# The last stage moved inside the experts' block, and the prompt compressor in two wide calls

**Profiler page.** The page is one execution under the profiler, slowest core; times in us unless marked ns, Lnnn a source line. Parts: engine busy times, 40 slices in busy tenths (PEclk is TensorE's granted clock), DMA queues, the critical chain, the costliest instruction groups (busy, mean ns, idle before and its releaser), DMA issues. The chain is left out here.

```text
span 1283.0 us, 20296 instructions
## 1 busy us (share of the span) xinstructions
PE 1065.4 (83%) x8142; PEld 799.3 (62%) x8144; DVE 514.2 (40%) x1046; ACT 337.0 (26%) x768; POOL 173.0 (13%) x209
## 2 busy tenths in 40 slices
PE   2999997999989989658899999769993699887670
PEld 2999997999856646545788888657453333332220
DVE  5433332324267767433556657424126111010106
ACT  4000001231146555222455544400111011010102
POOL 0600000500015525100110010000000111110100
PEclk7899999899969999678899999779995699898985
DMA  8122231346379998797555351076507599999945
GB/s 257 53 85 84 84 101 35 95 126 203 107 265 319 326 318 279 241 301 247 198 197 197 132 197 67 1 279 207 219 27 322 195 421 424 423 423 424 424 190 225
DMA packets 98832, 279.60 MB, mean 218 GB/s; under 512 B 17412, under 2 KB 72480, under 8 KB 87072
## 3 DMA queue, kind: packets, MB, share of 16 engines
q1 hardware_dynamic: 88896, 228.87, 50.1%
q0 software_dynamic: 6976, 42.48, 8.8%
q10 hardware_dynamic: 2880, 7.14, 1.5%
HBM read 264.21 MB, written 69.53 MB: 260 GB/s over the span
## 5 line engine op out<-in xcount | busy, mean ns | idle before, releaser
L2993 PE MATMUL ex_up_ps<-ex_w_up,ex_hT 128*64 128x512 f32 x512 | 126.9, 652 | 27.4 <-DMA ex_w_up<-in_expert_w_up 26.4
L123 PE MATMUL proj_acc<-w_in_upper,hT_upper 128*128 128x328 f32 x352 | 111.9, 318 | 13.7 <-DVE w_in_rest L117 7.0
L125 PE MATMUL proj_acc<-w_in_upper,hT_rest 128*128 128x328 f32 x352 | 110.6, 314 | 0.0
L2993 PEld LDWEIGHTS ex_up_ps<-ex_w_up,ex_hT 128*64 128x64 f32 x512 | 42.3, 149 | 100.8 <-issue 91.4
L123 PE MATMUL merge_ps<-hT_upper,merge_w_upper 128*128 128x272 f32 x256 | 76.4, 298 | 5.1 <-DVE merge_w_rest L117 5.1
L124 PE MATMUL proj_acc<-w_in_rest,hT_upper 128*128 128x328 f32 x252 | 79.8, 317 | 0.0
L123 PEld LDWEIGHTS proj_acc<-w_in_upper,hT_upper 128*128 128x128 f32 x352 | 66.9, 190 | 15.2 <-issue 14.6
L123 PE MATMUL sn_hp<-sn_xT,cmp_w_upper 128*128 128x256 f32 x256 | 76.3, 298 | 0.0
L124 PE MATMUL merge_ps<-hT_rest,merge_w_upper 128*128 128x272 f32 x256 | 75.5, 295 | 0.0
L125 PE MATMUL merge_ps<-hT_upper,merge_w_rest 128*128 128x272 f32 x256 | 75.3, 294 | 0.0
L124 PE MATMUL sn_hp<-sn_xT,cmp_w_upper 128*128 128x256 f32 x256 | 73.1, 286 | 0.0
(11 more groups left out here) (473 smaller groups left out, 2123.5 us busy)
## 6 DMA issues: line engine op xcount, KB each, us to landing
ex_w_up<-in_expert_w_up SPq DMA_DIRECT2D x32, 2048.0 KB, 29.4
ex_w_down<-in_expert_w_down SPq DMA_DIRECT2D x32, 1024.0 KB, 31.6
out_dil_sample<-in_cache_dil_w SPq DMA_DIRECT2D x8, 4088.0 KB, 28.4
sd_kv_g<-in_cache_dil_w SPq DMA_DIRECT2D x32, 512.0 KB, 8.5
w_in_chunk<-in_w_in SPq DMA_DIRECT2D x11, 1312.0 KB, 6.0
merge_w<-in_w_in SPq DMA_DIRECT2D x16, 512.0 KB, 5.2
out_dil_sample<-in_cache_dil_w SPq DMA_DIRECT2D x8, 1016.0 KB, 19.0
merge_gates_scratch<-qT_dil ACTq DMA_DIRECT2D x16, 272.0 KB, 4.5
```

The source lines that it names most:

```text
L123: pe.matmul(out, a[0], b[0], start=first, stop=False)
L125: return pe.matmul(out, a[1], b[0], start=False, stop=last)
L2993: ins = pe.matmul(up_ps[r, q, :], hT[:, q, c, r], wu[slot][:, u, c, :], start=c == 0, stop=c == KD - 1)
```

**Timings so far.**

- time, median of 3 runs: 1290.55 us (1287.32 to 1294.92)
- the profiled execution: its time, its span: 1284.85 us, 1283.0 us
- TensorE busy, share of the span: 83%
- VectorE, ScalarE, GpSimd busy: 40%, 26%, 13%
- mean granted clock of TensorE: 0.903
- the gates of `finish_rows`, first and last product: 223.7 and 345.3 us
- the last scatter of expert rows, on GpSimd: 1246.19 us, for 0.98 us
- DMA share in 1246 to 1250, 1250 to 1253, 1256 to 1260 us: 0.23, 0.00, 1.00
- the last store is issued: 1280.66 us

**Computes.**

```python
def compress_kv(k, pe, w1, w2):          # k: (b, t, 2 groups, 64), called for the keys and for the values
    ...
    blocks = jnp.concatenate([kc[:, :-1], kc[:, 1:]], axis=2) + pe[None, None, :, None, :]
    flat = blocks.transpose(0, 1, 3, 2, 4).reshape(b, n_chunk - 1, g, CMP_BLOCK * d)
    return jax.nn.gelu(flat @ w1) @ w2

def rms_norm(x, g):
    xf = x.astype(jnp.float32)
    inv = lax.rsqrt(jnp.mean(xf * xf, axis=-1, keepdims=True) + RMS_EPS)
    return (xf * inv * g.astype(jnp.float32)).astype(x.dtype)

# finish_layer: return x + hier_moe(h, ...)    each token: weight0 * y0 + weight1 * y1
y_prompt = rms_norm(xp, norm_final)
y_sample = rms_norm(xs, norm_final)
```

**Change tried.** Compressor: the 32 transposes fill two PSUM tiles, keys and values; VectorE copies one whole tile out and ScalarE the other; the hidden layer is 16 matmuls of 2 groups by 31 columns for the keys and 16 for the values; the second merge gate stands ahead of the transposes, where it stood behind the first two sets. The helpers `compress_*` are gone.

Last stage: the engines go on inside the experts' block. After their own wait for the last scatters, SyncE loads the first expert row of each token, ScalarE's queue the second one (before: both rows of a tile in one transfer). The sample tile comes first. ScalarE multiplies the second row by its weight, GpSimd adds it to x, VectorE adds the first row with its weight; the rest is as before. The gain of the norm is loaded by SyncE ahead of the counted turns of the experts.

```diff
+                    def hidden(kv):
+                        pe.wait_ge(s_xT[kv], 1)
+                        for j in range(16):
+                            ins = pe.matmul(hp[kv][:, :, 0:n - 1], self.w1[:, kv, j, :],
+                                            xT[:, kv, j % 8, :, j // 8:j // 8 + n - 1], start=j == 0, stop=j == 15)
+                        ins.then_inc(s_h, 1)
+
                     merge_gate(0)
                     bias_pe(pe, kp)
+                    merge_gate(1)
                     pe.wait_ge(s_src, 16 * 4 * NT)
-                    self.compress_pe(pe, b, lambda kg, j: src[:, kg, 2 * j:2 * j + 2, :].rearrange("c a d -> c (a d)"), 0,
-                                     lambda kg: None, lambda kg: merge_gate(kg + 1))
-                    for m in range(6, 2 * KD):
+                    for kv in range(2):
+                        for j in range(8):
+                            for g in range(KVH):
+                                ins = pe.transpose(tp[kv][:, (2 * j + g) * n:(2 * j + g + 1) * n],
+                                                   src[:, 2 * kv + g, 2 * j:2 * j + 2, :].rearrange("c a d -> c (a d)"), self.ident[:n, :n])
+                        ins.then_inc(s_tp, 1)
+                    merge_gate(2)
+                    hidden(0)
+                    merge_gate(3)
+                    hidden(1)
+                    merge_gate(4)
+                    pe.wait_ge(s_g, 2)
...
+                    for m in range(5, 2 * KD):
                         merge_gate(m)
...
+                def load_y(eng, j, m):
+
+                    for q in range(2):
+                        eng.wait_ge(s_y[q], 16 * m + 16 * (FIXED // 2) + 16)
+                        eng.nop(nofuse=True)
+                    for i, t in enumerate(order):
+                        eng.dma_start(yg[:ROWS[t], t, j, :], self.y_d[2 * t * P + j:2 * (t * P + ROWS[t]):2, :]).then_inc(s_yl[j][i], 16)
...
                     m = last_turns(sp)
+                    sp.dma_start(gain[:, :], self.i["norm_final"].partition_broadcast(P)).then_inc(s_g, 16)
                     with sp.Fori(0, m) as i:
...
+                    load_y(sp, 0, m)
+                    for i, t in enumerate(order):
+                        sp.wait_ge(s_o, i + 1)
+                        sp.dma_start(y_out[t], x2[:ROWS[t], t, :]).then_inc(s_st, 16)
...
+                    for i, t in enumerate(order):          # GpSimd
+                        n = ROWS[t]
+                        pool.wait_ge(s_w1, i + 1)
+                        pool.tensor_tensor(x2[:n, t, :], x2[:n, t, :], yg[:n, t, 1, :], ALU.add).then_inc(s_x1, 1)
...
+                    load_y(act, 1, m)
+                    act.activation(ms[:, 1, 0:1], self.eps[:, :], ACT.Sqrt).then_inc(s_t, 1)
...
+                    weigh(0)
+                    weigh(1)
+                    for i in range(NT + 1):
+                        rms(i)
+                        if i + 2 <= NT:
+                            weigh(i + 2)
...
+                    for i, t in enumerate(order):          # VectorE
                         n = ROWS[t]
-                        dve.wait_ge(s_y[t], 16)
-                        for j in range(2):
-                            ins = dve.scalar_tensor_tensor(x2[:n, t, :], yg[:n, t, j, :], wt[:n, j, t:t + 1], x2[:n, t, :],
-                                                           ALU.mult, ALU.add)
...
+                        dve.wait_ge(s_yl[0][i], 16)
+                        dve.wait_ge(s_x1, i + 1)
+                        dve.scalar_tensor_tensor(x2[:n, t, :], yg[:n, t, 0, :], wt[:n, 0, t:t + 1], x2[:n, t, :],
+                                                 ALU.mult, ALU.add).then_inc(s_x, 1)
+                        if i > 0:
+                            norm(i - 1)
                     norm(NT)
...
+        yg = p.place_at("fi_y", [P, NT + 1, 2, D])
...
-        p.experts(wu, wd, ex_aT, blk, turns)
-        p.finish(x2, wt)
+        p.experts(wu, wd, ex_aT, x2, yg, wt, blk, turns)
```

More of the change, by code:

```diff
@@ L396, in finish_rows @@
             ra = self.sb(s, "rot_products", [P, 2, 4, 3 * 8 * HALF])
+            xT = self.sb(s, "pc_xT", [P, 2, 8, KVH, n])
+            hid = self.sb(s, "pc_hidden", [P, 2, KVH, n])
             tp = [self.ps(s, f"pc_tp{j}", [P, 512]) for j in range(2)]
-            hp = [self.ps(s, f"pc_hp{j}", [P, 512]) for j in range(2)]
+            hp = [self.ps(s, f"pc_hp{j}", [P, 512])[:, 0:KVH * n].rearrange("p (g c) -> p g c", g=KVH) for j in range(2)]
             kp = self.ps(s, "pc_kp", [P, 512])
-            b = self.compress_buffers(s, "pc", n, tp, hp, kp, self.lsem("pc_transposed"),
-                                      [self.lsem("pc_xT_by_dve"), self.lsem("pc_xT_by_act")])
+            s_tp, s_h, s_g = self.sem("pc_transposed"), self.sem("pc_hidden_summed"), self.sem("pc_gelu_done")
+            s_xT = [self.sem("pc_k_xT_copied"), self.sem("pc_v_xT_copied")]
+            s_kv, s_out = self.sem("pc_compressed"), self.sem("pc_compressed_copied")
             s_qc = self.lsem("q_copied")
@@ L413, in finish_rows @@
             HT = T // 2
-            _, bias_pe, bias_copied, bias_ready = self.bias_steps
+            _, bias_pe, bias_copied, bias_read = self.bias_steps
             self.credit()
@@ L475, in merge_gate @@
                             ins.then_inc(s_mm, 1)
+                    def hidden(kv):
[4 more added lines that the diff above has]
+                        ins.then_inc(s_h, 1)
                     merge_gate(0)
                     bias_pe(pe, kp)
+                    merge_gate(1)
                     pe.wait_ge(s_src, 16 * 4 * NT)
-                    self.compress_pe(pe, b, lambda kg, j: src[:, kg, 2 * j:2 * j + 2, :].rearrange("c a d -> c (a d)"), 0,
-                                     lambda kg: None, lambda kg: merge_gate(kg + 1))
-                    for m in range(6, 2 * KD):
+                    for kv in range(2):
[10 more added lines that the diff above has]
+                    pe.wait_ge(s_g, 2)
+                    bias_read(pe)
+                    for g in range(KVH):
+                        pe.matmul(kp[:, 0:n - 1], self.w2k[:, g, :], hid[:, 0, g, 0:n - 1], start=g == 0, stop=g == 1)
+                    for g in range(KVH):
+                        ins = pe.matmul(kp[0:n - 1, P + g * HD:P + (g + 1) * HD], hid[:, 1, g, 0:n - 1], self.w2v[:, :],
+                                        start=True, stop=True)
+                    ins.then_inc(s_kv, 1)
+                    for m in range(5, 2 * KD):
                         merge_gate(m)
@@ L502, in _ @@
                     merge_sigmoid(0)
-                    bias_ready(act)
-                    self.compress_act(act, b, 0, lambda kg: merge_sigmoid(kg + 1))
-                    for m in range(5, 2 * KD):
+                    merge_sigmoid(1)
+                    act.wait_ge(s_tp, 2)
+                    act.copy(xT[:, 1], tp[1][:, :].rearrange("p (j g c) -> p j g c", j=8, g=KVH)).then_inc(s_xT[1], 1)
+                    merge_sigmoid(2)
+                    bias_read(act)
+                    for kv in range(2):
+                        act.wait_ge(s_h, kv + 1)
+                        act.activation(hid[:, kv, :, 0:n - 1], hp[kv][:, :, 0:n - 1], ACT.Gelu_apprx_tanh,
+                                       bias=self.pe_bias[:, kv:kv + 1]).then_inc(s_g, 1)
+                    for m in range(3, 2 * KD):
                         merge_sigmoid(m)
@@ L544, in rotate_dil @@
                             "p (a h d) -> p a h d", a=3, d=HD)[:, :, 0:2 * DH])
[L546 to L553, removed]
                     split_merge_w(0)
@@ L558, in _ @@
                     bias_copied(dve, kp)
-                    self.compress_dve(dve, b, 0, kcT, vc, between_copies)
+                    rotate_dil(0)
+                    split_merge_w(3)
+                    dve.wait_ge(s_tp, 1)
+                    dve.tensor_copy(xT[:, 0], tp[0][:, :].rearrange("p (j g c) -> p j g c", j=8, g=KVH)).then_inc(s_xT[0], 1)
+                    split_merge_w(4)
+                    split_merge_w(5)
+                    rotate_dil(1)
+                    split_merge_w(6)
+                    dve.wait_ge(s_kv, 1)
+                    dve.tensor_copy(kcT, kp[:, 0:n - 1]).then_inc(s_out, 1)
+                    dve.tensor_copy(vc, kp[0:n - 1, P:2 * P]).then_inc(s_out, 1)
                     split_merge_w(7)
@@ L697, in mask @@
         return self.masks_b[:, a:a + n]
[L700 to L793, removed]
     def prompt_nsa(self, rows, qrot, kcT, vc, spare, oT):
@@ L2831, in _, with experts @@
                     ts(self.table[:, :, :].rearrange("p n x -> p x n"), tb[:, :, :], float(NOBODY), None, ALU.add).then_inc(self.s_tab, 1)
-    def experts(self, wu, wd, aT, blk, turns):
+    def experts(self, wu, wd, aT, x2, yg, wt, blk, turns):
         nc = self.nc
@@ L2851, in experts @@
             ys = self.sb(s, "ex_y", [P, 2, D])
+            gain = self.sb(s, "fi_gain", [P, D])
```

(97 more changed lines are left out.)

**Outcome.** The kernel takes 1270.55 us (median; 1269.26 to 1275.22), against 1288.93 us before, measured beside it (1286.02 to 1294.92). The two profiled executions lie closer together, 1283.0 and 1269.7 us of span, 13.3 us apart.

What follows compares the result with a forecast made beforehand. The prediction took TensorE to set the pace in the merge stage and VectorE's work per tile to count at the end. Savings of 8 + 5 - 1 = 12 us gave 1279 us, range 1271 to 1287.

Steps and rivals of the forecast that it cites:

- Halving the count of the hidden layer's matmuls saves 5 to 7 us: Compressor in the merge stage: 32 matmuls of 62 columns, 7.3 to 9.6 us, replace 64 of 31 columns, 14.6 us.
- Hiding the source's wait saves 2.3 us: Merge stage: TensorE's 2.3 us wait for the compressor's source hides behind the second gate.
- Together about 8 us: Merge stage: fewer compressor matmuls and the hidden source wait save about 8 us, and the next stages follow earlier.
- a shifted clock grant: Rival: it and later DMA waits swallow the compressor's 8 us, last stage's chain costs more; about 1293 us, no separate chance.
- The reload goes out about 2 us earlier: Start of the last stage: the reload, issued at 1252.59 us after a DMA pause of some 2.5 us, moves about 2 us earlier.
- The last stage then gains, at 3.2 us a tile in place of 3.9, for 5 us in all: Last stage: one of VectorE's three passes of 1.28 us goes to ScalarE and GpSimd; end near 1278, 5 us saved.
- The gain's 0.5 MB costs 1.2 us in the experts' stage: Loading the norm's gain in a stage limited by weights from DRAM gives 1.2 us back.

**Why the prediction was right in direction and too small.**

The forecast was faster by 12 us, to 1279 us, within 1271 to 1287 us. The kernel came out at 1270.55 us, 18.4 us faster. The main cause of the gain is the compressor's half: with it alone the kernel took 0.9842 (0.98 to 0.9885) of the time of before, about 20 us less, and with the last stage's half alone 1.0006 (0.9977 to 1.0034), the same. The forecast had 8 us and 4 us for the two, the 4 us being 5 us less 1 us for the load of the norm's gain.

- **Halving the count of the hidden layer's matmuls saves 5 to 7 us: right, and a little more.** 14.6 us fell to 7.4 us. A group of 16 float32 matmuls took 3.65 us with 31 columns and 3.68 us with 62 at full clock, so at these widths the columns cost nothing and the count is all. The Trainium skill, "TensorE: Matmul & The Clock Gate", section "LDWEIGHTS (loading the stationary operand)", says that a weight load takes its number of columns divided by 1.2 in ns, whatever its number of rows. Worked out from that page, an estimate of 107 ns for 128 columns; the trace comes near it, with 3.68 us for 32 loads and products (two to a matmul), 115 ns each.
- **Hiding the source's wait saves 2.3 us: mis-sized.** 2.3 us is what one trace showed. The same wait lasted 4.5 us in a second trace of the old compressor and 5.2 us where only this order was put back in the new one, and in all three TensorE ran at half clock for some 3 us or more behind it (3.3 us of half clock from 236.7 us on in the trace of before). With the old order put back in the new compressor the gates' stage took 116.9 us in place of 108.6, so 8.3 us hung on a wait of 5.2.
- **"Together about 8 us" for the compressor: this is the step that failed; it was about 20 us.** It took the durations from one trace and left the granted clock out of the gain; the forecast named a shifted clock grant only as something that could swallow it. The profiled execution of before (1284.85 us) lay below the median (1290.55 us) and ran at full clock from 240 us on. In two other traces with the old compressor (the last stage's half alone; the second gate moved ahead of the wait) TensorE went back to 1.2 in place of 2.4 GHz again and again between 240 and 290 us, with a mean granted clock as low as 0.66 in ten us, though it was busy all the time; 10.3 and 8.5 us of full speed were missing there. In the four traces with the whole new compressor it was 0, 0, 1.3 and 1.6 us. The gates' stage took 121.6 and 132.0 us with the old compressor in its old order, and 108.6 to 110.2 us with the new one: 11 to 23 us less. With the 64 matmuls in four groups put back alone, the stage grew by 15.6 us: 6.6 us of work at full speed, 6.6 us of missing clock and 2.4 us of idle time. The middle of the two traces with the old compressor in its old order, less the mean of the four with the new one, gives an estimate of where the 20 us lie: 6.9 us are matmuls and transposes at full speed, 3.5 us idle time in the stage, 7.0 us missing clock and 1.1 us the entry below, 18.5 us in all.
- **A term that the forecast did not have: 1.1 us at the block's entry.** All traces of the new compressor show TensorE idle for 4.0 us ahead of the first gate, all traces of the old one 5.1 us. The old helper had ten counted semaphores that SyncE raises in a small block of its own ahead of this one; they are gone. That these increments are the 1.1 us is inferred from code and times and wasn't tested by itself.
- **The reload goes out about 2 us earlier: right, it was 3.1 us** (3.3 us behind the last scatter's start in place of 6.4).
- **The last stage then gains, at 3.2 us a tile in place of 3.9, for 5 us in all: wrong, it gained 0.4 us.** The forecast let GpSimd and VectorE work side by side at their undisturbed durations. They didn't: three of VectorE's ten passes took 3.24, 3.27 and 3.35 us in place of 1.28, which is 6.0 us, and GpSimd's add took 2.33 us where the row of another form had 1.89. Besides, VectorE waits for the chain over ScalarE and GpSimd: its first pass began 7.9 us behind the reload's issue, where it began 4.1 us behind it with both expert rows added by VectorE (3.9 us later; the forecast had some 3 us), and a later wait for GpSimd's add took 2.3 us. So 6.0 us of longer passes and 6.2 us of waits stand against the five passes of 1.28 us, 6.4 us, that were taken off VectorE. With both expert rows added by VectorE and nothing left on GpSimd, the stage took 30.3 us in place of 36.4, and the kernel 1264.01 us. With five GpSimd adds put back that nobody waits for, VectorE's passes took 6.9 us more in sum and the stage 37.3 us. The Trainium skill, "SBUF — State Buffer", section "Who interferes with whom", states that a VectorE instruction with two inputs in SBUF contends with a GpSimd instruction that reads SBUF. By the same section of the Trainium skill, the port pair that the two engines share is an exclusive lock. The traces agree: the 3.35 us pass began 0.07 us behind an add and ended 1.08 us behind that add's end, and all eight long passes of the two kernels with GpSimd's adds end 1.07 or 1.08 us behind the end of one.
- **The gain's 0.5 MB costs 1.2 us in the experts' stage: not shown either way.** From the last gate to the last scatter it is 900.9 us before and 901.0 us after, but over the nine traces this stretch takes 895.4 to 903.2 us, with and without that load, so 1.2 us can't be told from it.

So the size was missed twice, in opposite directions: 12 us too little for the compressor, 4 us too much for the last stage. That the time came out 8.5 us from the forecast and no further is luck in part, since the one error took off from the other.

What stays open: what exactly in the old order lets the clock fall again and again over 50 us, and in which share of the executions. The wait is not it alone (without it 8.5 us were still missing between 240 and 290 us), the 64 matmuls in four groups gave 4.8 us between 240 and 280 us in the one trace taken, and the four-step transposes and copies weren't tried by themselves. One trace of before lost 4.7 us in the gates and one with the same compressor 14.5 us, so the share of the clock in the gain is known to a few us only.

**What to carry to other kernels.**

Where a short matmul's cost does not depend on its columns, put groups side by side in one call: here 32 matmuls fewer were 7 us less. Less time at half clock went with it (1.7 to 3.4 us of full speed missing in the stage, 8.3 us with four groups), but that rests on few traces. Before work is moved from VectorE to GpSimd, look whether VectorE's instructions beside it read two tensors in SBUF: then the move can cost more than the pass it takes away, as it did here (36.4 against 30.3 us). And where the execution profiled lies away from the median, ask which stage differs from one execution to the next, and size a change of that stage by more than one trace.

**What the runs showed of the hardware that was not expected.**

TensorE that is busy without a gap, on products of 272 columns with small groups of short ones between, had a mean granted clock of only 0.66 to 0.84 in some ten-us stretches (a part of each at 1.2 in place of 2.4 GHz), in one execution and not in another whose code is the same up to there. The single times of the kernel before spread from 1282.5 to 1296.4 us over 49 runs; those of the four kernels with the whole new compressor stay within 3 to 6 us each, over four runs each.

GpSimd's add of 128x1024 float32 took 2.34 us when it wrote over one of its inputs and 1.89 us when it read one tensor twice and wrote elsewhere, and this second form 2.14 to 2.87 us when it began while a VectorE pass was running.
